# First modulation of a two-layer diffusion backbone: by groups of outputs instead of by chunks of inputs

**Profile.** One profiled execution on the slowest core, in us unless ns is written; L12 is line 12 of the kernel. 1 busy time (PEld: TensorE's weight loads), 2 busy tenths in 40 slices (PEclk: granted clock), 3 DMA queues, 4 the chain that ended last, 5 costly groups with the idle time before them and its releaser, 6 DMA issues.

```text
span 2778.6 us, 42501 instructions
## 1 busy us (share of the span) xinstructions
PE 2686.4 (97%) x16327; PEld 2559.6 (92%) x16327; DVE 2032.6 (73%) x3501; ACT 1248.3 (45%) x2254; POOL 263.1 (9%) x279
## 2 busy tenths in 40 slices
PE   7999999999988899999999999999999998999999
PEld 5999999989978789999999999999988987889998
DVE  6888878854477758887878578787875587677875
ACT  4242424343488742424243434343443488544543
POOL 1000000040333210000000100000012234000000
PEclk9999999999999999999999999999999999999999
DMA  6334342322100224343433223324223102233233
GB/s 234 120 99 145 99 141 95 122 71 68 33 14 10 78 77 128 100 135 109 129 107 114 88 80 107 114 91 137 92 83 89 46 14 56 82 102 105 91 107 91
DMA packets 288341, 264.09 MB, mean 95 GB/s; under 512 B 11982, under 2 KB 266356, under 8 KB 287120
## 3 DMA queue, kind: packets, MB, share of 16 engines
q1 hardware_dynamic: 286608, 256.86, 30.3%
q10 hardware_dynamic: 896, 4.46, 0.4%
q0 software_dynamic: 640, 0.09, 0.0%
HBM read 255.08 MB, written 2.10 MB: 93 GB/s over the span
## 4 chain that ended last, share of the span: by engine, by line
PE 84%; DVE 7%; ACT 5%; issue 2%; POOL 0%; DMA 0%; SPq 0%; DVEq 0%; POOLq 0%; ACTq 0%
PE pair L487 12%; PE pair L488 12%; PE pair L495 12%; PE pair L1159 9%; PE pair L1161 9%; PE pair L1160 9%; PE pmid L2622 2%; PE pair L1819 2%; PE pair L1821 2%; PE pair L1820 2%; PE psum L1161 1%; PE psum L1159 1%; PE psum L1160 1%; PE pair L750 1%; PE pair L751 1%
## 5 line engine op out<-in xcount | busy, mean ns | idle before, releaser
L487 PE MATMUL pair<-s_six,d_tile 128*128 128x384 f32 (+1 forms) x1160 | 398.1, 343 | 0.5 <-DVE s_six L1660 0.5
L488 PE MATMUL pair<-s_six,d_tile 128*128 128x384 f32 (+1 forms) x1160 | 397.3, 343 | 0.0
L1043 DVE SCALAR_TENSOR_TENSOR pmid<-mod_raw,cs_rows 128x1024 f32<-128x1024 f32 x256 | 314.0, 1227 | 4.4
L1327 ACT ACTIVATE p_hi<-p_raw 128x512 fp32r<-128x512 f32 x360 | 224.7, 627 | 205.1 <-DVE p_raw L1357 115.4
L1628 DVE SCALAR_TENSOR_TENSOR xT<-pair,mv,xT 128x384 f32<-128x384 f32 (+2 forms) x320 | 149.4, 515 | 208.1 <-PE pair L495 203.9
L1159 PE MATMUL pair<-h_lo,p_hi 128*128 128x384 f32 (+1 forms) x864 | 278.4, 322 | 5.7 <-ACT sg L1372 5.7
L1159 PE MATMUL pair<-t_lo,p_hi 128*128 128x384 f32 (+1 forms) x864 | 277.8, 321 | 0.6 <-ACT sg L1372 0.6
L1160 PE MATMUL pair<-h_hi,p_hi 128*128 128x384 f32 (+1 forms) x864 | 277.6, 321 | 0.0
L1161 PE MATMUL pair<-h_hi,p_lo 128*128 128x384 f32 (+1 forms) x864 | 277.6, 321 | 0.0
L1160 PE MATMUL pair<-t_hi,p_hi 128*128 128x384 f32 (+1 forms) x864 | 277.6, 321 | 0.0
L1161 PE MATMUL pair<-t_hi,p_lo 128*128 128x384 f32 (+1 forms) x864 | 277.5, 321 | 0.0
(11 more groups left out here) (368 smaller groups left out, 6451.5 us busy)
## 6 DMA issues: line engine op xcount, KB each, us to landing
mod_raw<-in_w_mod_rows SPq DMA_DIRECT2D x128, 512.0 KB, 3.3
p_raw<-in_w_ffn_gate SPq DMA_DIRECT2D x36, 1024.0 KB, 5.6
p_raw<-in_w_ffn_up SPq DMA_DIRECT2D x36, 1024.0 KB, 5.5
d_raw<-in_w_ffn_down SPq DMA_DIRECT2D x96, 384.0 KB, 3.5
w_raw<-in_w_in SPq DMA_DIRECT2D x32, 512.0 KB, 4.0
w_raw<-in_w_ffn_gate SPq DMA_DIRECT2D x16, 512.0 KB, 3.9
w_raw<-in_w_ffn_up SPq DMA_DIRECT2D x16, 512.0 KB, 4.1
d_raw<-in_w_ffn_down SPq DMA_DIRECT2D x32, 256.0 KB, 2.8
```

Source lines behind the costliest of these rows:

```text
L487: eng.matmul(dst, wh, rl, start=k == 0, stop=False)
L488: eng.matmul(dst, wh, rh, start=False, stop=False)
L1043: eng.scalar_tensor_tensor(pmid[:, 0:D_MODEL], mod_raw[:, m % 2, :], 1.0, cs_rows[:, j, :], ALU.mult, ALU.mult, accum_out=mod[:, m, j:j + ...
L1327: eng.activation(chunked(p_hi[n]), src, ACT.Copy).then_inc(g_hi, 1)
```

**Timings so far.**

- time, median of 3 runs (lowest, highest): 2782.64 us (2781.54, 2784.97)
- the profiled execution's own time, its span: 2780.36 us, 2778.6 us
- busy over the span: PE, DVE, ACT, POOL: 97%, 73%, 45%, 9%
- PE busy in 20-30, 30-40, 40-50, 50-60 us: 9.06, 8.03, 7.84, 10.00 us
- granted TensorE clock in 20-30, 30-40, 40-50, 50-60 us: 1.00, 0.83, 0.66, 1.00
- moved by DMA in 10-20, 20-30, 30-40, 40-50 us: 400, 424, 158, 209 GB/s

**Task.**

```python
def rms_norm(x, gain=None):
    xf = x.astype(jnp.float32)
    return xf * lax.rsqrt(jnp.mean(xf * xf, axis=-1, keepdims=True) + EPS)
def modulate(h, shift, scale):
    return h * (1.0 + scale) + shift
def swiglu(h, w_gate, w_up, w_down):
    return (jax.nn.silu(h @ w_gate) * (h @ w_up)) @ w_down
...
for l in range(2):
    mx = (silu(c) @ w_mod[l] + b_mod[l]).reshape(B, 9, 1, D)        # w_mod[l]: 1024 x 9216
    mc = (silu(c_ctx) @ w_mod[l] + b_mod[l]).reshape(1, 9, 1, D)
    x  = x  + 0.5 * mx[:, 2] * swiglu(modulate(rms_norm(x),  mx[:, 0], mx[:, 1]), ...)   # x: 512 x 1024
    xc = xc + 0.5 * mc[:, 2] * swiglu(modulate(rms_norm(xc), mc[:, 0], mc[:, 1]), ...)   # xc: 256 x 1024
    ...   # token mixing (three mixers), then a second swiglu block of the same form
```

**Modification.**

`w_mod`'s first 2048 columns are now loaded in four groups of outputs: group g holds the shift and the scale columns of chunks 2g and 2g+1, all 1024 input rows, in pieces of 256 columns (1 KB). The scale halves of all four groups are issued first thing from ScalarE's queue. SyncE issues the shift half of group 0 behind x, then the two first weight tiles, then the other shift halves. A group's product runs over all eight input chunks, two in each stripe of partitions, and the turn adds the four stripes by a small matmul with `row_sum`. Products, turns and vectors of groups 1 to 3 stand between the products of the opening; `x_unit` and its pass are gone (the scale reads the spread inverse norm from `psum2`), the low part of every odd chunk is made on GpSimd, and each chunk of h is done for all 768 tokens before the next. The first spread of `cs` stands at the last chunk, the second behind the last product of the opening.

```diff
+        mod_first = sb("mod_first", [P, MOD_GROUPS, KD, MOD_GROUP * P], F32, "sarea", 0)
+        mod_rows = sb("mod_rows", [P, MOD_GROUP * P], F32, "wring", hi_at + slot_bytes)
...
+        def chunk_no(q, p, k):
+            return chunks_at(q) + (KD * p + k if q else 2 * k + p)
+
         def on_pool(i):
 
             q, p, k = i // (2 * KD), i // KD % 2, i % KD
-            return norms[q]["tail"] and k % 2 == 1 and not (norms[q]["late"] and p == 1)
+            if q == 0:
+                return i // 2 % 2 == 1
+            return k % 2 == 1 and not (norms[q]["late"] and p == 1)
...
         def norm_scale(eng, q, p, k):
 
             t, a, b, m, at = norm_chunk(q, p, k)
             if k == 0:
                 eng.wait_ge(n_spread, roots_at(q) + p + 1)
-                eng.wait_ge(mv_ready, norms[q]["mods"])
                 if p == 0 and q:
                     wait_low(eng, chunks_at(q))
+            if q == 0:
+                eng.wait_ge(mv_ready, 2 * (k // 2 + 1))
+            elif k == 0:
+                eng.wait_ge(mv_ready, norms[q]["mods"])
             if k >= ring(q, p):
-                wait_low(eng, at - ring(q, p) + 1)
-            if q == 0:
-                eng.wait_ge(n_unit, k + 1)
-                eng.tensor_scalar(t, x_unit[:, k, a:b], mv[:, 0, k, m:m + 1], mv[:, 1, k, m:m + 1], ALU.mult, ALU.add)\
-                   .then_inc(n_t, 1)
-                return
+                wait_low(eng, chunk_no(q, p, k - ring(q, p)) + 1)
...
+        def first_open_pe(eng, tiles):
+
+            for k in range(KD + 1):
+                if k % 2 == 0 and k // 2 + 1 < MOD_GROUPS:
+                    mod_product(eng, k // 2 + 1)
+                if k % 2 == 1 and k // 2 + 1 < MOD_GROUPS:
+                    mod_turn(eng, k // 2 + 1)
+                if k == KD - 1:
+                    cs_spread_out(eng, 0)
+                for j, (t, o) in ((1, tiles[1]), (0, tiles[0])):
+                    c = k - j
+                    if not 0 <= c < KD:
+                        continue
+                    if c == 0:
+                        eng.wait_ge(w_lo_done, t.n(1))
+                        eng.wait_ge(acc_free[o.odd], o.half())
+                    if j == 0:
+                        wait_low(eng, 2 * (c + 1))
+                    for p, (a, b, _) in enumerate(norm_parts(0)):
+                        part_product(eng, o, c, wtile(t), h_moving, a, b, c == 0, c == KD - 1, acc_done if p else None)
+            cs_spread_out(eng, 1)
+
+        def first_open_act(eng):
+
+            for k in range(KD):
+                for p in range(2):
+                    norm_hi(eng, 0, p, k)
+                if k % 2 == 0 and k // 2 + 1 < MOD_GROUPS:
+                    mod_row_copy(eng, k // 2 + 1)
+            cs_rows_copy(eng, 0)
+            cs_rows_copy(eng, 1)
+            split_hi(eng, Nth(2, 1, 0), WIDTHS[2], Nth(0, 1, FF_O0[0]))
+
+        def first_open_dve(eng):
+
+            for k in range(0, KD, 2):
+                first_vectors(eng, k // 2)
+                for p in range(2):
+                    norm_scale(eng, 0, p, k)
+                if k == 0:
+                    split_lo(eng, Nth(0, 1, 0), WIDTHS[0])
+                for p in range(2):
+                    norm_scale(eng, 0, p, k + 1)
+                for p in range(2):
+                    norm_lo(eng, 0, p, k)
+                if k == 0:
+                    split_lo(eng, Nth(1, 1, 0), WIDTHS[1])
...
+        MOD_STRIPES = 4
+        MOD_STRIPE = P // MOD_STRIPES
+
+        def mod_product(eng, g):
+
+            eng.wait_ge(mod_first_loaded[g], 32)
+            if g:
+                eng.wait_ge(mod_row_copied, g)
+            for k in range(KD):
+                at = k % MOD_STRIPES * MOD_STRIPE
+                last = eng.matmul(pmid[at:at + 2, 0:MOD_GROUP * P], cs[:, k, :], mod_first[:, g, k, :], start=k < MOD_STRIPES,
+                                  stop=k >= KD - MOD_STRIPES)
+            last.then_inc(mod_done, 1)
+
+        def mod_row_copy(eng, g):
+
+            eng.wait_ge(mod_done, g + 1)
+            if g:
+                eng.wait_ge(mod_turned, g)
+            eng.activation(mod_rows[:, :], pmid[:, 0:MOD_GROUP * P], ACT.Copy).then_inc(mod_row_copied, 1)
+
+        def mod_turn(eng, g):
+
+            eng.wait_ge(mod_row_copied, g + 1)
+            eng.wait_ge(row_sum_step, MOD_STRIPES - 1)
             for u in range(MOD_GROUP):
-                last = eng.transpose(pmid[:, u * P:(u + 1) * P], mod_rows[:, u * P:(u + 1) * P], ident[:, :])
+                at = MOD_GROUP * P + 2 * (MOD_GROUP * g + u)
+                last = eng.matmul(pmid[:, at:at + 2], mod_rows[:, u * P:(u + 1) * P], row_sum[:, :], start=True, stop=True)
             last.then_inc(mod_turned, 1)
+
+        def first_vectors(eng, g):
+
+            eng.wait_ge(mod_turned, g + 1)
+            for which, group, add in ((0, 1, 1.0), (1, 0, 0.0)):
+                at = MOD_GROUP * P + 2 * (MOD_GROUP * g + 2 * group)
+                bias = vecs[:, 0, V_BMOD + group * KD + 2 * g:V_BMOD + group * KD + 2 * g + 2]
+                eng.scalar_tensor_tensor(mv[:, which, 2 * g:2 * g + 2, :], pmid[:, at:at + 4].rearrange("p (t j) -> p t j", j=2),
+                                         add, bias.rearrange("p (t a) -> p t a", a=1).broadcast_to([P, 2, 2]), ALU.add, ALU.add)\
+                   .then_inc(mv_ready, 1)
...
-        def first_mod_load(eng, k):
-
-            eng.dma_start(mod_first[:, k, :], w_mod[0][k * P:(k + 1) * P, 0:START_MOD * P]).then_inc(mod_first_loaded[k], 16)
+        def first_mod_load(eng, g, group):
+
+            w = MOD_GROUP * P // 2
+            src = w_mod[0].rearrange("(k p) n -> p k n", p=P)[:, :, group * KD * P + g * w:group * KD * P + (g + 1) * w]
+            eng.dma_start(mod_first[:, g, :, group * w:(group + 1) * w], src).then_inc(mod_first_loaded[g], 16)
 
         @block.sync
         def _(sp):
@@ -2790,9 +2839,10 @@
             for tc in range(TOK // P):
                 src = x[0, tc * P:(tc + 1) * P, :] if tc < SEQ // P else ctx_in[0, tc * P - SEQ:(tc + 1) * P - SEQ, :]
                 sp.dma_start(x_rows[:, tc, :], src).then_inc(x_loaded[tc], 16)
-            for k in range(KD // 2, KD):
-                first_mod_load(sp, k)
+            first_mod_load(sp, 0, 0)
             first_loads(sp, blocks[0])
+            for g in range(1, MOD_GROUPS):
+                first_mod_load(sp, g, 0)
...
-                if o >= 2:
-                    mod_product(pe, o - 2)
...
+            mod_product(pe, 0)
             first_spread(pe)
-            for k in range(KD // 2, KD):
-                mod_product(pe, k)
-            mod_turn(pe)
+            mod_turn(pe, 0)
...
-            for k in range(KD // 2):
-                first_mod_load(act, k)
+            for g in range(MOD_GROUPS):
+                first_mod_load(act, g, 1)
...
-            for k in range(KD):
-                first_unit_rows(dve, k)
-            dve.wait_ge(mod_turned, 1)
-            dve.tensor_copy(mod[:, 0:START_MOD, :].rearrange("p (n u) j -> p n u j", u=MOD_GROUP),
-                            pmid[:, 0:MOD_GROUP * P].rearrange("p (u n s) -> p n u s", n=START_MOD // MOD_GROUP,
-                                                               s=MOD_STRIPE)[:, :, :, 0:2]).then_inc(mod_started, 1)
             for b in blocks:
                 if b[:2] == "ff":
                     inst = int(b[2])
                     if inst == 0:
-                        mod_vectors(dve, 0, 0)
-                        open_dve(dve, X_NORM[0, 0])
+                        first_open_dve(dve)
```

More of the change, by code:

```diff
@@ L221 @@
 MOD_GROUP = 4
+MOD_GROUPS = START_MOD // MOD_GROUP
 PAIR_PLACES = [(p, up, h) for p in range(3) for up in range(2) for h in range(2) if (p, up, h) != (2, 1, 1)] + [(2, 1, 2), (2, 1, 3)]
@@ L284, in program @@
         h_lo = sb("h_lo", [P, KD, TOK], F32R, "harea", KD * TOK * 4)
-        x_unit = sb("x_unit", [P, KD, TOK], F32, "harea", 0)
         x_rows = sb("x_rows", [P, TOK // P, D_MODEL], F32, "harea", 0)
@@ L375, in program @@
         eps = sb("eps", [P, 1], F32)
-        mod_first = sb("mod_first", [P, KD, START_MOD * P], F32, "sarea", 0)
-        mod_rows = sb("mod_rows", [P, MOD_GROUP * P], F32, "harea", KD * TOK * 4)
+        row_sum = sb("row_sum", [P, 2], F32)
+        mod_first = sb("mod_first", [P, MOD_GROUPS, KD, MOD_GROUP * P], F32, "sarea", 0)
+        mod_rows = sb("mod_rows", [P, MOD_GROUP * P], F32, "wring", hi_at + slot_bytes)
         crows = sb("crows", [P, P], F32, "scratch", 3 * TOK * 4)
@@ L402, in program @@
         cs_spread, cs_rows_done = sem("cs_spread"), sem("cs_rows_done")
-        mod_first_loaded = [sem(f"mod_first_loaded{k}") for k in range(KD)]
+        mod_first_loaded = [sem(f"mod_first_loaded{g}") for g in range(MOD_GROUPS)]
         mod_zeroed, mod_done, mod_row_copied = sem("mod_zeroed"), sem("mod_done"), sem("mod_row_copied")
-        mod_turned, mod_started = sem("mod_turned"), sem("mod_started")
```

(111 more changed lines are left out.)

**After the run.** About level: a run takes 0.46% more time than it did.

| | before | after |
|---|---|---|
| time, median (lowest, highest) of 6 runs each | 2782.68 us (2779.95, 2784.97) | 2795.92 us (2792.15, 2796.91) |
| ratio to before, 95% interval | | 1.0046 [1.0033, 1.0059] |
| span of the profiled execution | 2778.6 us | 2795.1 us |

The kernel is 13.2 us slower. The forecast was 2.5 us slower, 2785 us, with 2792 as the upper end of its range.

A forecast was written before the change was run, and what follows sets the result against it. The prediction took TensorE to bound the kernel (2686.4 of 2778.6 us). An opening of 21.0 + 6.2 + 3 + 4.6 = about 35 us, started at about 31, put the next pair 2.5 us later: 2785 us, range 2778 to 2792.

The forecast's parts named there:

- the shift of the next pair's first product: First product of the second pair of weight tiles, at 63.17 us before: forecast near 66 us, 2.5 us later.
- the chain behind the last product: End of the opening: spread of cs, copy, split, table load and SiLU in a row, about 5.2 us instead of 0.5.
- The length of the opening: From the opening's first product to the next pair's first product: about 35 us, against 21.0 us before.
- the products of three groups: Modulation products put between the opening's products: two rounds of 1.04 us for each group, 6.2 us in all.
- the turns: Small turns put between the products of the opening: about 1 us.
- a last wait: Between the products of the opening, a wait for the last group's vectors: about 2 us.
- the old 21.0 us: Kernel before: from the first product of the opening at 42.13 us to the next pair at 63.17 us.
- Its start: Start of the opening: group 1 whole at about 31 us; to break even it must start at 28 us.
- The strongest way to the other side: Loads ahead of the opening: short pieces as fast as long, group 1 there by 25 us, kernel at 2778 us.

**Why the prediction was wrong.**

**The direction was right, the size was not: 2.5 us forecast, 13.2 us measured.** The largest chance, 0.58, stood on a change within 0.2%; the kernel became 0.46% slower, and slower by over 0.2% had been given 0.27. By the traces, the loss is made up of 1.5 us by which the work of the opening ends later, 3.7 us of added wait behind it, 2.9 us of low clock behind that wait, and 5.1 us (the rest of the difference of the medians) in later stages. The main cause, 6.6 of the 13.2 us, is TensorE's wait behind the opening and the clock that falls in it. The second spread of cs was moved behind the last product, so ScalarE's copy of it, the split of the next weight tile, the table load and the SiLU run one after another with TensorE idle for 4.27 us, where it had waited 0.53 us; the products that follow run at a granted clock of 0.50 until about 74 us. With this order of the spread and its copy alone put into the kernel before, it took 2787.70 us, 5.4 more than before, with the same 4.27 us of wait; with the spread moved ahead of the last products in the changed kernel, and the table loaded earlier, that kernel took 2788.92 us, 7.0 less.

**The step that failed: the prediction took the effect of the change to be the shift of the next pair's first product, and put everything behind it at nothing.** That product came 5.2 us later (68.41 against 63.17 us) where 2.5 were forecast; nearly all of that difference is the later start of the opening. Behind it another 8.0 us were lost: 2.9 by the low clock and 5.1 in later stages.

**The wait was foreseen, the clock behind it was not.** The prediction put the chain behind the last product at 4.6 us more and left out what TensorE does after it. Behind 4.27 us of idle time the clock was at its lower level, 1.2 GHz, for some 6 us, and 8 matmuls of 384 columns ran in 2 us instead of 13 or 14. With the wait filled by products that nobody reads, the next pair started at the same time, ran at 1.00, and 2.7 us came back by the SiLU of its gate tile. The Trainium skill, "TensorE: Matmul & The Clock Gate", section "HAM oscillation — how this bites in real kernels", tells of a kernel in which waits between groups of matmuls sent the clock down, so that each next group started cold. The trace agrees: 0.50 from 68 to 74 us behind this wait, 1.00 where the wait was 1.17 us or was filled.

**The length of the opening was right as a sum, in part by luck.** The prediction added the products of three groups, the turns, a last wait and the chain behind the opening to the old 21.0 us and came to 35 us, from the product of group 1 to the next pair. From 33.40 to 68.41 us it is 35.0, but the terms missed both ways. The three products took 7.0 us instead of 6.2, as the first ran at the lower clock; the turns took 2.4 instead of about 1; the waits between the products came to 1.1 instead of about 2. The 4.6 us of the chain held about 1 us for the spread itself, which was already in the old 21.0; the first spread, which moved into the opening, was not counted. And the old opening began at the lower clock (0.66 from 40 to 50 us), where the new one ran at 1.00 in the same stretch.

**Its start was 2.4 us later than put in.** The prediction took group 1 to be whole at about 31 us, an estimate without a sum behind it; TensorE waited for it until 33.40. What was missed is the time that a load waits in its queue before it is issued. Group 1's shift half stood in SyncE's queue behind two weight tiles, whose issues held that queue from 5.85 to 20.42 us; issued at 20.46, it landed at 33.35. No run changed that order, so what an earlier issue would give is not shown. ScalarE's queue was held too: four DMAs of 1 MB in pieces of 1 KB took 12.15 us to issue, against 2.19 us for the same bytes in 8 KB rows, and the small work behind them (SiLU of c, on which the transposes of x wait) came late, so that x was transposed from 16.16 us instead of 13.12. In this trace that is not what set 33.40, as TensorE was free again 2.07 us before. With the pieces alone in the kernel before, ScalarE's queue was held 12.40 us, TensorE waited 2.46 us for a slab, the opening started at 46.16 us instead of 42.13, and the kernel took 2787.07 us, 4.8 more. The Trainium skill, "DMA: Bandwidth & Descriptors", section "Issuing engines are not separate DMA queues", says that DMAs from all issuing engines interleave on the same 16 DMA engines, and that issuing from several saves only sequencer time, which is usually small. The trace is in line with the first half: with SyncE's loads beside them, the scale halves took 18.5 us to land although they were issued first. On the second half the measurement decides: here the issue itself took 12.15 us of ScalarE.

**5.1 us arose later: the traces show them as clock, and what sets that clock stays open.** Behind the SiLU of the next gate tile both profiled executions show the same 16030 matmuls and about as much idle time of TensorE (71.5 us after, 72.0 before), but after the change it is busy 8.9 us longer, at lower granted clocks. That is more than 5.1 us because the profiled execution of the changed kernel is the slowest of its six (2796.91 us) and that of the kernel before one of its faster ones (2780.36). Being late accounts for little of it: the kernel before, shifted by 7.6 us without any wait, took 9.4 us more, and shifted by 2.1 us, 3.6 more, which leaves 1.5 to 1.9 us, not clear of noise. Nor does the wait behind the opening account for it: with that alone put into the kernel before, the SiLU came 6.5 us later and the kernel took only 5.4 more. The changed kernel with that wait undone is 2.3 us late at the SiLU and 6.6 us at the end, the one with its wait filled 5.4 and 9.3. So in the medians the kernels with the changed opening lose some 4 to 5 us in later stages, more than the variants of the kernel before. Each of these differences is known only to within 2.5 to 4 us, and whether the new opening brings them about, and by which part, stays open.

**The strongest way to the other side did not come true.** It needed group 1 by 25 us; TensorE got it at 33.40.

**What to carry to other kernels.**

When work is moved behind the last product of a stage, write down which engine's steps then stand in a row before the next product, and add to their sum the slow products that a clock at half level leaves behind: here 3.7 us of added wait cost 6.6. A load that is cut by outputs instead of by inputs comes in shorter pieces; look at how long its issue holds the queue of the engine that issues it, and put nothing urgent behind it. Date a load from its issue, and its issue from what stands ahead of it in the same queue: here the load that the opening waited for stood behind two weight tiles and was issued at 20.46 us. An early start counts only by what is left of it at the first product of the next stage: here the opening began 5.4 us earlier and its work still ended 1.5 us later.

**What the runs showed of the hardware.**

The clock of later stages is not a property of the kernel alone. The whole stretch from the SiLU of the next gate tile to the end, in the kernel before and then after, columns as the window, its length, PE busy, PEld busy, DVE busy, ACT busy, POOL busy, granted clock, DMA share and GB/s:

```profile
71.77:2778.60 2706.83, 2634.86 (x16030) 2521.15 (x16028) 1989.29 (x3421) 1219.73 (x2208) 252.37 (x252) 1.00 0.30 91
```

```profile
79.86:2795.10 2715.24, 2643.77 (x16030) 2529.33 (x16028) 1990.28 (x3421) 1219.71 (x2208) 251.97 (x252) 0.99 0.30 91
```

The instructions are as many and PE is idle about as long, but it is busy 8.9 us more. Two stages in the kernel before:

```profile
555.00:575.00 20.00, 17.60 (x102) 14.95 (x101) 16.09 (x27) 12.48 (x22) 5.43 (x5) 1.00 0.26 74
...
2280.00:2360.00 80.00, 69.79 (x516) 64.64 (x514) 61.56 (x129) 66.33 (x154) 36.73 (x23) 0.98 0.19 49
```

and about the same work in the kernel after:

```profile
564.00:586.30 22.30, 19.65 (x98) 17.34 (x97) 15.63 (x26) 12.13 (x21) 5.46 (x5) 0.85 0.23 66
...
2293.60:2376.00 82.40, 72.27 (x513) 67.35 (x512) 61.45 (x128) 65.99 (x153) 36.75 (x23) 0.94 0.19 47
```

The stages are those of the second norm and of the second layer's attention. They take 2.3 and 2.4 us more, with TensorE idle for about as long (2.7 and 10.1 us after, 2.4 and 10.2 before), but granted 0.85 and 0.94 instead of 1.00 and 0.98. In the kernel before shifted by 2.1 us with twelve extra products, whose program there is unchanged, the second of these stages took 83.7 us of its profiled execution, at 0.92:

```profile
2286.10:2369.80 83.70, 73.88 (x516) 69.32 (x515) 61.91 (x129) 66.45 (x154) 36.70 (x23) 0.92 0.18 47
```

The profile of each kernel is one execution, and times differ from one to the next: the shifted kernel's eleven runs lay between 2782.92 and 2790.14 us (the profiled one is the slowest), and 28 runs of the kernel before between 2779.83 and 2786.48.

Also not expected: the four 1 MB loads from ScalarE in 1 KB pieces blocked its queue five to six times as long as in 8 KB rows (12.15 and 12.40 us against 2.19), far more than the DMA engines themselves slowed (327 GB/s from 20 to 30 us in the kernel after, 424 in the kernel before). Short pieces are not the only thing that holds a queue: SyncE's issues of the two first weight tiles (512 KB each, in rows of 4 KB) behind the loads of `w_mod` took 8.27 and 6.26 us in the kernel after, and 1.51 and 13.71 us in the kernel before.
